# Latent blocks of a PEER mixer: each pick's 128x128 diagonal matmul becomes two of 64x64 on quarters of the array

## The chip, the cores and the metric

One NeuronCore of one Trainium2 chip runs the whole program; the metric is the device time of one execution in microseconds. The engines are TensorE (PE, with its weight loads as PEld), VectorE (DVE), ScalarE (ACT), GpSimd (POOL) and SyncE (SP); transfers run on 16 DMA engines that all queues share.

## The reference

Two transformer layers (DEPTH = 2) of width 1024 over 384 tokens: 128 context tokens and 256 latent ones. Each layer mixes tokens (attention, Fourier, neighbourhood attention, pooling), and then runs a PEER mixer: every token picks 16 of 16,384 experts for each of 8 heads, and

```
a = einsum('td,tkd->tk', x, u[idx])                      # 128 picks k per token t
y = einsum('tk,tkd->td', g * gelu(a), v[idx])            # d = 1024
```

where `idx` are each token's own experts and `g` a softmax over the 16 picks of a head. So every token reads 128 rows of `u` and 128 rows of `v`, 4 KB each, in f32. This PEER part fills most of the time.

## The kernel before, in words

The 384 tokens are NB = 3 blocks of 128, one token to a partition: block 0 is the context, blocks 1 and 2 the latents. In a layer the token mixer runs first; then the PEER part handles the blocks one after another, 128 picks a block, in 32 groups of four. For one pick of a block:

- POOL gathers the picked row of `u` for each of 128 tokens into slot m of `u_rows` (L458), and the row of `v` into slot m of `v_rows` (L464). There are four slots of each (m = 0 to 3), so a slot is used again every fourth pick. Before a gather into a slot POOL waits until the slot is free: `u_free` counts DVE's dot products, `v_free` the picks that PE has finished. POOL issues in a fixed order: u of the next group's pick m, then v of this group's pick m, m by m; before each group it copies the four indices into `cur` (L447).
- DVE takes the dot product of the `u` rows with the block's activations (L989).
- After four dots ACT applies the gelu (L763), DVE multiplies by the softmax weight (L996), and ACT writes four 128x128 matrices `diag` that hold the weight of a token on the diagonal (L767). It writes `diag[m]` when PE has finished the pick that used it last.
- PE multiplies `diag[m]` into `v_rows[m]` and adds to the accumulator y in PSUM: two f32 matmuls of 128x512, one for each half of the 1024 columns (L1373). An f32 matmul stands in the trace as two MATMUL records, each with a weight load, so a pick has four. The last of them raises `v_free`.

At the end of a block DVE reads y, multiplies by the gate and adds it to x (`update`, L1003); for blocks 0 and 1 that stands behind the first group of dots of the next block, for block 2 at the end of the layer. Between blocks ACT takes the exponentials of the next block's softmax (`weights_exp`, L699), and DVE divides them (`shares`) ahead of the block's first dot product.

In layer 0 PE also computes layer 1's adaLN map in between: for every 16 picks eight matmuls on `ada_tile` (L1062) and two small ones (L1068). In block 0 PE also makes the queries and key scores from which the top experts are found; in blocks 1 and 2 it has picks and the map alone. The slots, the counts of the semaphores and the program order of each engine are written out by hand; nothing is scheduled by a compiler. In blocks 1 and 2 the instructions of PE, ACT, DVE and POOL run in hardware loops over 16 picks.

Of the kernel before, what the change touches and what calls it, by code (L numbers as in the profile page):

```python
# [12 lines left out]
D = 1024  # L13
# [98 lines left out]
def program(nc, ins, outs):  # L112
    with ExitStack() as ctx:
# [13 lines left out]
        ps_y = [ps_turn, ps_top, ps_turn]  # L127
        ps_row = [ps_pt, ps_sc[0], ps_sc[1]]
# [93 lines left out]
        product = hT[:].rearrange("p k n -> p (k n)")[:, 0:D]  # L222

# [103 lines left out]
        y_cleared = sem("y_cleared")  # L327
# [164 lines left out]
        def _(act):  # L492
# [59 lines left out]
            for l in range(DEPTH):  # L552
# [183 lines left out]
                for b in range(NB):  # L736
# [54 lines left out]
        def _(dve):  # L791
# [41 lines left out]
            for l in range(DEPTH):  # L833
# [142 lines left out]
                for b in range(NB):  # L976
# [68 lines left out]
        def _(pe):  # L1045
# [56 lines left out]
            for l in range(DEPTH):  # L1102
# [251 lines left out]
                for b in range(NB):  # L1354
# [8 lines left out]
                    for half in range(2):  # L1363
                        M.matmul(y[:, half * 512:(half + 1) * 512], zeros[:], zero_by[:, half * 512:(half + 1) * 512],
                                 start=True, stop=True, skip_group_check=True)

                    def group(base, g):
                        first = turn * PICKS + base * (BODY * GROUP) + g * GROUP
                        for m in range(GROUP):
                            pe.wait_ge(diag_ready, first + m + 1)  # L1370
                            pe.wait_ge(v_landed[m], (turn * (PICKS // SLOTS) + base * BODY + g + 1) * 16)
# [32 lines left out]
                    if b == 0:  # L1404
                        for i in range(ITS):
                            iteration(i)
                    else:
                        with pe.Fori(0, ITS) as i:
                            iteration(i)
# [79 lines left out]
```

## Time and profile before

| | |
|---|---|
| median of 3 runs | 3200.74 us (3194.46 to 3222.13) |
| the profiled execution | span 3216.6 us from its first to its last instruction; the page gives no other time of it |
| PE, DVE, ACT, POOL busy | 75%, 49%, 18%, 56% of the span |
| bytes moved | 911.56 MB, of which the gathers 810.02 MB |
| first and last matmul on the picks, layer 0 | 411.5 to about 852 us (context block), 862 to 1260 (latent block 1), 1270 to 1672 (latent block 2) |
| the same, layer 1 | 1968 to 2399, 2409 to 2806, 2815 to 3205 |

A timeline row gives the start, the time taken, engine, line, operation, what it writes and reads, how many instructions were merged, and in brackets the engine's idle time before it with what ended it. Rows of PE are modelled at their ends: a 128x512 record is drawn as 592 ns, while records that follow each other start 429 ns apart. PEclk is the clock that TensorE was granted: 1.00 is 2.4 GHz, 0.50 is 1.2 GHz. "DMA" in the rows by stretch is the mean busy share of the 16 DMA engines.

### The profile page before, as it was taken

Reading aid. Unit: us, or ns where it says so; the run is one execution under the profiler, and the core shown is the slowest. Engines: PE = TensorE matmul, PEld = TensorE weight load, DVE = VectorE, ACT = ScalarE, POOL = GpSimd, SP = SyncE. Lnnn points to the kernel's source line nnn. Section 1 sums busy time; section 2 is a strip of 40 time slices with the busy share of each in tenths; the row PEclk is TensorE's granted clock in tenths of the full one; section 3 lists DMA queues with packets and bytes.
Section 4 is the critical chain, followed back from the end, with each engine's and each line's share of the span. In section 5 each row is a group of like instructions: output and inputs, shape, how many; then the busy total and the mean of one; then the engine's idle time right before and its main releaser. Section 6 shows DMA issues by size and latency. Waiting matters only on the chain.

```text
span 3216.6 us, 28330 instructions
## 1 busy us (share of the span) xinstructions
PE 2414.2 (75%) x6859; PEld 1120.4 (35%) x6859; DVE 1573.3 (49%) x3852; ACT 566.0 (18%) x1553; POOL 1805.3 (56%) x1795
## 2 busy tenths in 40 slices
PE   6999777887777777777759987778766666676665
PEld 2565633443222222222227565333322222222222
DVE  0013556688543656434341245567864456644344
ACT  0223221212111111111112412112111111111111
POOL 3000155666677777677750004656667777677775
PEclk8998899999999998899999899989999999999999
DMA  8630479999999998999972017988899999899997
GB/s 260 197 97 14 131 281 325 334 329 331 328 362 360 348 363 316 350 355 359 366 272 79 32 44 245 321 299 320 299 321 340 339 339 332 309 354 332 333 337 287
DMA packets 319503, 911.56 MB, mean 283 GB/s; under 512 B 28577, under 2 KB 119989, under 8 KB 319285
## 3 DMA queue, kind: packets, MB, share of 16 engines
q0 software_dynamic: 222976, 810.02, 69.8%
q1 hardware_dynamic: 93108, 92.31, 8.9%
q10 hardware_dynamic: 3328, 8.20, 0.7%
q8 instruction: 36, 0.59, 0.1%
q14 instruction: 55, 0.44, 0.0%
HBM read 908.06 MB, written 2.36 MB: 283 GB/s over the span
## 4 chain that ended last, share of the span: by engine, by line
DMA 28%; PE 26%; issue 18%; POOL 14%; DVE 9%; ACT 2%; POOLq 1%; PEld 1%; ACTq 0%; DVEq 0%; SPq 0%; PEldq 0%; another core or an unknown queue 0%
DMA room<-in_peer_v_dram,cur 20%; PE ps L1373 11%; POOL room L458 7%; POOL room L464 7%; DMA room<-in_peer_u_dram,cur 6%; DVE junk L989 4%; PE ps L1127 3%; PE ps L1306 3%; DMA ring<-in_w_ada_dram 2%; PE ps L1286 2%; PE ps L1156 1%; PE ps L1233 1%; PE ps L1259 1%; ACT hT L539 1%; DVE best_i L935 1%
## 5 line engine op out<-in xcount | busy, mean ns | idle before, releaser
L1373 PE MATMUL ps<-room,diag 128*128 128x512 f32 x3072 | 1577.1, 648 | 677.7 <-DMA room<-in_peer_v_dram,cur 655.8
L989 DVE CUSTOM_DVE_ANT_0 junk<-room,h 128x1024 f32<-128x1024 f32 x768 | 941.5, 1226 | 963.6 <-DMA room<-in_peer_u_dram,cur 930.4
L458 POOL DMA_INDIRECT room<-in_peer_u_dram,cur x768 | 890.7, 1160 | 525.7 <-issue 193.7
L1373 PEld LDWEIGHTS ps<-room,diag 128*128 128x128 f32 x3072 | 567.0, 201 | 1648.5 <-issue 1338.1
L464 POOL DMA_INDIRECT room<-in_peer_v_dram,cur x768 | 811.9, 1057 | 291.3 <-issue 222.4
L447 POOL COPY cur<-idx 128x4 uint32 (+1 forms) x192 | 66.9, 348 | 561.5 <-DVE idx L921 560.7
L763 ACT ACTIVATE gelu<-dots 128x4 f32<-128x4 f32 x192 | 39.4, 205 | 1705.0 <-DVE dots L989 1543.1
L767 ACT ACTIVATE diag<-ident,weight 128x128 f32<-128x128 f32 x768 | 264.2, 393 | 195.4 <-PE ps L1373 107.1
L1306 PE MATMUL ps<-hT,ring 128*128 128x384 f32 (+2 forms) x512 | 149.4, 446 | 0.0
L1306 PEld LDWEIGHTS ps<-hT,ring 128*128 128x128 f32 x512 | 92.3, 190 | 57.5 <-issue 11.5
L1127 PE MATMUL ps<-ring,hT 128*128 128x256 f32 x480 | 109.9, 389 | 2.2 <-PE ps L1127 1.2
L1062 PE MATMUL ps<-ring,silu_c 128*2 128x256 f32 x384 | 89.1, 393 | 23.2 <-DMA ring<-in_w_ada_dram 21.6
L877 DVE TENSOR_REDUCE nmax<-ps 128x1 f32<-128x384 f32 (+1 forms) x48 | 22.5, 469 | 157.4 <-PE ps L1233 137.2
L1127 PEld LDWEIGHTS ps<-ring,hT 128*128 128x128 f32 x480 | 92.7, 196 | 18.2 <-issue 5.0
L1286 PE MATMUL ps<-ring,mixT 128*128 128x256 f32 x288 | 72.9, 415 | 22.0 <-DVE junk L964 21.2
L1062 PE MATMUL ps<-ada_tile,silu_c 128*2 128x256 f32 x384 | 86.8, 379 | 0.0
L996 DVE TENSOR_TENSOR weight<-gelu,gw 128x4 f32<-128x4 f32 x192 | 31.2, 163 | 100.9 <-ACT gelu L763 96.2
L1286 PEld LDWEIGHTS ps<-ring,mixT 128*128 128x128 f32 x288 | 59.7, 210 | 33.4 <-DVE junk L964 22.8
L989 DVE DVE_READ_ACCUMULATOR2_ANT dots<- 128x1 f32 x768 | 62.8, 82 | 0.0
L1062 PEld LDWEIGHTS ps<-ring,silu_c 128*2 128x2 f32 x384 | 32.7, 87 | 76.2 <-DMA ring<-in_w_ada_dram 24.9
L841 DVE TENSOR_TENSOR ada<-ada_raw 128x96 f32<-128x96 f32 x2 | 0.5, 258 | 103.8 <-ACT ada_raw L533 103.8
L1062 PEld LDWEIGHTS ps<-ada_tile,silu_c 128*2 128x2 f32 x384 | 30.7, 85 | 57.8 <-issue 13.1
(179 smaller groups left out, 1540.0 us busy)
## 6 DMA issues: line engine op xcount, KB each, us to landing
ring<-in_w_ada_dram SPq DMA_DIRECT2D x24, 1024.0 KB
ada_tile<-in_w_ada_dram SPq DMA_DIRECT2D x24, 1024.0 KB
ring<-in_w_in_dram SPq DMA_DIRECT2D x14, 1024.0 KB
ring<-in_peer_wq_dram SPq DMA_DIRECT2D x14, 1024.0 KB
room<-in_peer_u_dram,cur POOLq DMA_INDIRECT x768
room<-in_peer_v_dram,cur POOLq DMA_INDIRECT x768
ring<-in_w_out_dram SPq DMA_DIRECT2D x6, 1024.0 KB
ln_g<-in_ln_g_dram ACTq DMA_DIRECT2D x4, 512.0 KB, 4.0
```

The costliest lines, as they stand in the source:

```text
L447: ins_ = nc.gpsimd.tensor_copy(cur[:, g % BODY, :], idx[:, step % 2, bass.ds(base * BODY * GROUP + g * GROUP, GROUP)] if not isinstance(ba ...
L458: nc.gpsimd.indirect_dma_start(u_rows[:, m, :], None, table_u, bass.IndirectOffsetOnAxis(cur[:, g % BODY, m:m + 1], 0)).then_inc(u_landed[ ...
L464: nc.gpsimd.indirect_dma_start(v_rows[:, m, :], None, table_v, bass.IndirectOffsetOnAxis(cur[:, g % BODY, m:m + 1], 0)).then_inc(v_landed[ ...
L539: ins_ = nc.scalar.activation(hT[:, k, b * P:(b + 1) * P], ps_turn[:, k * P:(k + 1) * P], ACT.Identity, bias=ada[:, sh + k, stream(b):stre ...
L763: nc.scalar.activation(gelu[:], dots[:], ACT.Gelu).then_inc(gelu_ready, 1)
L767: nc.scalar.activation(diag[:, m, :], ident[:], ACT.Copy, scale=weight[:, m:m + 1]).then_inc(diag_ready, 1)
L989: V.tensor_tensor_reduce(out=junk[:], in0=u_rows[:, m, :], in1=h2[:, b, :], scale=1.0, scalar=0.0, op0=ALU.mult, op1=ALU.add, accum_out=do ...
L1062: ins_ = M.matmul(ps_row[s][0:2, 0:WT], silu_c[:, :, k], w[:, k, :], start=(k == 0), stop=(k == KC - 1))
L1127: ins_ = M.matmul(out[:, 0:WT], hT[:, k, b * P:(b + 1) * P], w[:, k, :], start=(k == 0), stop=(k == KC - 1))
L1286: ins_ = M.matmul(ps_sc[(b * OUT_T + j) % 2][:, 0:WT], mixT[:, k, b * P:(b + 1) * P], ws[j][:, k, :], start=(k == 0), stop=(k == KC - 1))
L1306: ins_ = M.matmul(to[:, lo:hi], w[:, k, half * P:(half + 1) * P], hT[:, k, lo:hi], start=(k == 0), stop=(k == KC - 1))
L1373: ins_ = M.matmul(y[:, half * 512:(half + 1) * 512], diag[:, m, :], v_rows[:, m, half * 512:(half + 1) * 512], start=False, stop=True, ski ...
```

## The change

For the latent blocks (b = 1 and 2, both layers) the matmuls of a pick change; the context block keeps the old code.

- A diagonal 128x128 matrix has only two 64x64 blocks that are not zero. Each half (512 columns) of a pick is now two matmuls of 64x64 by 64x512. For an even pick m the upper block goes from rows 0-63 to PSUM partitions 0-63 and the lower one from rows 64-127 to partitions 64-127, as before. For an odd pick the upper block writes partitions 64-127 and the lower one 0-63, of a second accumulator `y_swap` (PSUM banks 2 and 3). So the four matmuls of an even and an odd pick name four different quarters of the array.
- PE handles picks in pairs: it waits for the `diag` and the `v` rows of both before the first matmul of either. `v_free` is raised for the two picks in the second half of the pair.
- At the end of a latent block ACT waits for the last pick of the block, copies `y_swap` to SBUF (`swapped`, a free part of hT) and only then goes on to `weights_exp`. PE waits for that copy, and adds the swapped halves back into y with four matmuls of 64x64 by 64x512. DVE's `update` waits for these (`y_whole`).
- Two more zeroing matmuls at the start of a latent block, for `y_swap`.
- PE's hardware loop over 16 picks in the latent blocks is written out.

```diff
+                    if b > 0:
+                        act.wait_ge(v_free, (step + 1) * PICKS + SLOTS)
+                        st.give(nc.scalar.copy(swapped, y_swap), swap_copied)
                     if b + 1 < NB:
                         weights_exp(step + 1)
...
                         dve.wait_ge(v_free, (last + 1) * PICKS + SLOTS)
+                        if b > 0:
+                            st.take(y_whole)
                         st.step(V.tensor_tensor(product, ps_y[b], gate[:, stream(b), :], ALU.mult), y_free)
...
+                        for pair in range(GROUP // 2):
+                            for m in (2 * pair, 2 * pair + 1):
+                                pe.wait_ge(diag_ready, first + m + 1)
+                                pe.wait_ge(v_landed[m], landed)
                             for half in range(2):
-                                ins_ = M.matmul(y[:, half * 512:(half + 1) * 512], diag[:, m, :],
-                                                v_rows[:, m, half * 512:(half + 1) * 512], start=False, stop=True,
-                                                skip_group_check=True)
-                            ins_.then_inc(v_free, 1)
+                                c = slice(half * 512, (half + 1) * 512)
+                                for m in (2 * pair, 2 * pair + 1):
+                                    for lo in (0, 64):
+                                        to = lo if m % 2 == 0 else 64 - lo
+                                        ins_ = M.matmul((y if m % 2 == 0 else y_swap)[to:to + 64, c], diag[lo:lo + 64, m, lo:lo + 64],
+                                                        v_rows[lo:lo + 64, m, c], start=False, stop=True, skip_group_check=True)
+                                    if half == 1:
+                                        ins_.then_inc(v_free, 1)
...
-                        with pe.Fori(0, ITS) as i:
-                            iteration(i)
+                    for i in range(ITS):
+                        iteration(i)
+                    if b > 0:
+                        st.take(swap_copied)
+                        for half in range(2):
+                            for lo in (0, 64):
+                                ins_ = M.matmul(y[64 - lo:128 - lo, half * 512:(half + 1) * 512], ident[lo:lo + 64, lo:lo + 64],
+                                                swapped[lo:lo + 64, half * 512:(half + 1) * 512], start=False, stop=True,
+                                                skip_group_check=True)
+                        ins_.then_inc(y_whole, 1)
```

PE at the start of latent block 2 of layer 0, one group of four picks, before (`room` holds the rows of v; an f32 matmul is one row here and two records in the trace):

```order
L1364 MATMUL ps<-dftL,zeros 128x512 [waits y_free]
L1364 MATMUL ps<-dftL,zeros 128x512
...
L1373 MATMUL ps<-room,diag 128x512 [waits v_landed0]
L1373 MATMUL ps<-room,diag 128x512
...
L1373 MATMUL ps<-room,diag 128x512 [waits v_landed1,diag_ready]
L1373 MATMUL ps<-room,diag 128x512
...
L1373 MATMUL ps<-room,diag 128x512 [waits v_landed2,diag_ready]
L1373 MATMUL ps<-room,diag 128x512
```

The same place with the change, from the last picks of block 1 to the first of block 2 (`hT` holds the swapped copy):

```order
L1401 MATMUL ps<-room,diag 64x512 [waits diag_ready,v_landed3,v_landed2]
L1401 MATMUL ps<-room,diag 64x512 x7
L1438 MATMUL ps<-hT,ident 64x512 [waits swap_copied]
L1438 MATMUL ps<-hT,ident 64x512 x3
L1373 MATMUL ps<-dftL,zeros 128x512 [waits y_free]
L1376 MATMUL ps<-dftL,zeros 128x512
L1373 MATMUL ps<-dftL,zeros 128x512
L1376 MATMUL ps<-dftL,zeros 128x512
L1401 MATMUL ps<-room,diag 64x512 [waits diag_ready,v_landed1,v_landed0]
L1401 MATMUL ps<-room,diag 64x512 x7
```

A pick's own wait and two matmuls became one wait for two landings and eight matmuls for two picks; the fold stands between the blocks.

ACT at the end of latent block 1 of layer 0, before:

```order
L767 ACTIVATE diag<-ident,weight 128x128 [waits v_free] x2
L532 REGISTER_ALU
L533 ISA [waits col_done]
L533 COPY ada_raw<-ps 128x4
L777 REGISTER_ALU
L777 COMPARE_AND_BRANCH
L699 ACT_TABLE_LOAD
L699 ACTIVATE gw<-gw 128x128 [waits gexp_in]
```

and with the change:

```order
L537 COPY ada_raw<-ps 128x4
L781 REGISTER_ALU
L781 COMPARE_AND_BRANCH
L785 COPY hT<-ps 128x1024 [waits v_free]
L703 ACT_TABLE_LOAD
L703 ACTIVATE gw<-gw 128x128 [waits gexp_in]
```

The copy, with its wait for the block's last pick, now stands ahead of the exponentials of the next block.

## Rows read from the trace of the kernel before

**Rows 1.** The page, part 1: busy time, share of the span, instructions.
```profile
PE 2414.2 (75%) x6859; PEld 1120.4 (35%) x6859; DVE 1573.3 (49%) x3852; ACT 566.0 (18%) x1553; POOL 1805.3 (56%) x1795
```
**Rows 2.** By stretch, the four latent blocks: busy us by engine, clock, DMA share, GB/s.
```profile
870.00:1250.00 380.00, 284.90 (x639) 102.72 (x637) 197.46 (x409) 54.59 (x168) 273.53 (x270) 0.94 0.96 355
1280.00:1660.00 380.00, 280.60 (x633) 102.53 (x632) 155.01 (x271) 53.58 (x165) 276.36 (x268) 0.93 0.97 357
...
2415.00:2790.00 375.00, 242.77 (x482) 84.33 (x483) 196.10 (x407) 50.62 (x153) 280.46 (x270) 0.98 0.94 337
2820.00:3190.00 370.00, 249.99 (x483) 86.85 (x482) 156.45 (x274) 50.62 (x153) 276.04 (x268) 0.95 0.95 341
```
**Rows 3.** The page, part 5: busy us, mean ns; idle before, and its main releaser.
```profile
L1373 PE MATMUL ps<-room,diag 128*128 128x512 f32 x3072 | 1577.1, 648 | 677.7 <-DMA room<-in_peer_v_dram,cur 655.8
...
L464 POOL DMA_INDIRECT room<-in_peer_v_dram,cur x768 | 811.9, 1057 | 291.3 <-issue 222.4
```
**Rows 4.** Timeline, layer 1, latent block 2: PE, four picks back to back.
```profile
3195.59 7.15 PE L1373 MATMUL ps<-room,diag 128*128 128x512 f32 x16 [1.43 <-DMA room<-in_peer_v_dram,cur]
```
**Rows 5.** Waits of POOL: latent blocks of layer 0 first, then of layer 1.
```profile
POOL room L464 <- PE ps L1373: 23.4, 35, 2.3
...
POOL room L464 <- PE ps L1373: 5.4, 16, 0.8
```
**Rows 6.** Timeline, layer 1, block 1: v gathers into slot 0, matmuls of slot 1.
```profile
2491.47 0.95 POOL L464 DMA_INDIRECT room<-in_peer_v_dram,cur  x1 [0.30 <-issue]
...
2500.44 1.96 PE L1373 MATMUL ps<-room,diag 128*128 128x512 f32 x4 [1.07 <-DMA room<-in_peer_v_dram,cur]
...
2504.11 0.95 POOL L464 DMA_INDIRECT room<-in_peer_v_dram,cur  x1 [0.31 <-issue]
...
2513.21 1.95 PE L1373 MATMUL ps<-room,diag 128*128 128x512 f32 x4 [1.06 <-DMA room<-in_peer_v_dram,cur]
...
2515.46 1.10 POOL L464 DMA_INDIRECT room<-in_peer_v_dram,cur  x1 [0.30 <-PE ps L1373]
```
**Rows 7.** Timeline, layer 0, block 2: v gathers into slot 2, matmuls of slot 3.
```profile
1398.29 0.94 POOL L464 DMA_INDIRECT room<-in_peer_v_dram,cur  x1 [0.30 <-issue]
...
1408.76 1.96 PE L1373 MATMUL ps<-room,diag 128*128 128x512 f32 x4 [0.59 <-DMA room<-in_peer_v_dram,cur]
...
1411.10 0.97 POOL L464 DMA_INDIRECT room<-in_peer_v_dram,cur  x1 [0.30 <-issue]
...
1419.62 1.96 PE L1373 MATMUL ps<-room,diag 128*128 128x512 f32 x4 [0.55 <-DMA room<-in_peer_v_dram,cur]
...
1423.23 1.03 POOL L464 DMA_INDIRECT room<-in_peer_v_dram,cur  x1 [0.30 <-issue]
...
1432.23 1.95 PE L1373 MATMUL ps<-room,diag 128*128 128x512 f32 x4 [0.60 <-DMA room<-in_peer_v_dram,cur]
...
1434.57 1.01 POOL L464 DMA_INDIRECT room<-in_peer_v_dram,cur  x1 [0.30 <-issue]
```
**Rows 8.** Timeline of PE in the token mixer: matmuls on halves and quarters of the array.
```profile
230.35 0.38 PE L1195 MATMUL ps<-poolL,room 128*64 128x256 f32 x1
230.36 0.43 PE L1193 MATMUL ps<-poolP,room 128*64 128x128 f32 x2
...
235.44 1.51 PE L1207 MATMUL ps<-room,wp 64*64 64x384 f32 x8
```
**Rows 9.** By stretch, columns as in Rows 2: a fall of the granted clock.
```profile
2482.20:2485.60 3.40, 1.41 (x4) 0.51 (x4) 1.23 (x2) 0.46 (x2) 2.62 (x3) 0.98 0.93 320
2485.60:2489.00 3.40, 3.08 (x5) 1.02 (x4) 1.23 (x2) 0.00 (x0) 2.14 (x3) 0.52 1.01 406
```
**Rows 10.** Line L548: ACT's copy of a 128x1024 PSUM tile, ns min/median/max.
```profile
L548 ACT COPY gate<-ps x8: 1012/1012/1012, 207.1 to 1963.9; 128x1024 f32<-128x1024 f32 x8
```
**Rows 11.** Timeline, layer 0, from latent block 1 to 2: ACT's exponentials, DVE's first dot.
```profile
1254.64 0.31 ACT L699 ACTIVATE gw<-gw 128x128 f32<-128x128 f32 x1
...
1260.18 1.23 DVE L989 CUSTOM_DVE_ANT_0 junk<-room,h 128x1024 f32<-128x1024 f32 x1 [2.51 <-DMA room<-in_peer_u_dram,cur]
```

More of the change, by code:

```diff
@@ L326, in program @@
         diag_ready = sem("diag_ready")
-        y_cleared = sem("y_cleared")
+        swap_copied = sem("swap_copied")
+        y_whole = sem("y_whole")
         y_free = sem("y_free")
@@ L1365, in _ @@
                                  start=True, stop=True, skip_group_check=True)
+                        if b > 0:
+                            M.matmul(y_swap[:, half * 512:(half + 1) * 512], zeros[:], zero_by[:, half * 512:(half + 1) * 512],
+                                     start=True, stop=True, skip_group_check=True)
                     def group(base, g):
                         first = turn * PICKS + base * (BODY * GROUP) + g * GROUP
-                        for m in range(GROUP):
-                            pe.wait_ge(diag_ready, first + m + 1)
-                            pe.wait_ge(v_landed[m], (turn * (PICKS // SLOTS) + base * BODY + g + 1) * 16)
-                            for half in range(2):
-                                ins_ = M.matmul(y[:, half * 512:(half + 1) * 512], diag[:, m, :],
-                                                v_rows[:, m, half * 512:(half + 1) * 512], start=False, stop=True,
-                                                skip_group_check=True)
-                            ins_.then_inc(v_free, 1)
+                        landed = (turn * (PICKS // SLOTS) + base * BODY + g + 1) * 16
@@ new lines, in group @@
+                        if b == 0:
+                            for m in range(GROUP):
+                                pe.wait_ge(diag_ready, first + m + 1)
+                                pe.wait_ge(v_landed[m], landed)
+                                for half in range(2):
+                                    ins_ = M.matmul(y[:, half * 512:(half + 1) * 512], diag[:, m, :],
+                                                    v_rows[:, m, half * 512:(half + 1) * 512], start=False, stop=True,
+                                                    skip_group_check=True)
+                                ins_.then_inc(v_free, 1)
+                            return
@@ new lines, in group @@
+                        for pair in range(GROUP // 2):
+                            for m in (2 * pair, 2 * pair + 1):
+                                pe.wait_ge(diag_ready, first + m + 1)
+                                pe.wait_ge(v_landed[m], landed)
+                            for half in range(2):
+                                c = slice(half * 512, (half + 1) * 512)
[5 more added lines that the diff above has]
+                                    if half == 1:
+                                        ins_.then_inc(v_free, 1)
@@ L1402, in iteration @@
                                 next_map(i, g)
-                    if b == 0:
-                        for i in range(ITS):
-                            iteration(i)
-                    else:
-                        with pe.Fori(0, ITS) as i:
-                            iteration(i)
+                    for i in range(ITS):
+                        iteration(i)
+                    if b > 0:
+                        st.take(swap_copied)
+                        for half in range(2):
+                            for lo in (0, 64):
+                                ins_ = M.matmul(y[64 - lo:128 - lo, half * 512:(half + 1) * 512], ident[lo:lo + 64, lo:lo + 64],
+                                                swapped[lo:lo + 64, half * 512:(half + 1) * 512], start=False, stop=True,
+                                                skip_group_check=True)
+                        ins_.then_inc(y_whole, 1)
 _INS = ["x_prompt", "x_sample", "cache_attn_k", "cache_attn_v", "cache_na_k", "cache_na_v", "c", "c_ctx", "w_ada", "b_ada",
```

2 lines of the change are left out of this document (added).

## The prediction

> **What bounds the kernel now.** I read the page's busy times first: PE leads with 75% [rows 1], but the page models the ends of matmuls, so this number alone says little. The rows by stretch come next, for the four latent blocks that the change touches: there the DMA engines are busy 0.94 to 0.97 and PE's clock is granted at 0.93 to 0.98 [rows 2]. The costliest groups show that PE stands idle for 677.7 us ahead of the pick matmuls, 655.8 of them until a gather of v lands [rows 3]. So PE waits for data, and the data waits for POOL: in the timeline one gather follows the other with a gap of 0.30 us [rows 6, 7], and of the 291.3 us of idle time before v gathers most ends with nothing but the issue itself [rows 3]. The reader should see a stream that POOL and the DMA engines pace, at about 12.2 us for four picks, and PE as a consumer with time to spare.
>
> What PE does to that stream goes through the four v slots. POOL waited for PE ahead of v gathers for 23.4 us in the latent blocks of layer 0 and 5.4 us in those of layer 1 [rows 5], some of that being the plain gap. These 28.8 us are all that a faster release of the slots could give back directly.
>
> **PE's own cost.** Four picks back to back take 7.15 us, 1.79 a pick, or 0.43 us for each of its four records [rows 4]. With the change a pick has eight records of the same 512 columns. If four quarters run at once, a pair (16 records) takes 4 x 0.43 = 1.72 us, half of before. Two at a time is shown: eight records of 64x64 on two quarters, 384 columns each (0.32 us by the same rate), take 1.51 us, where one after the other would be 2.6 [rows 8]. Different data on two column halves is shown too: the second half's first matmul (L1193 at 230.36) starts 0.01 us behind the first half's third record [rows 8]. All four at once no row shows; I take 1.72 as both halvings are there, with 3.44 (two at a time) and 6.88 (none) as the far end.
>
> **The slot that waits for its neighbour.** An even pick's slot now comes free only after the odd pick's rows have landed and the pair is through. This is the term that decides. In layer 1 the v gather into slot 0 is issued at 2491.47 and 2504.11; slot 1's matmuls, where the pair could begin, start at 2500.44 and 2513.21, so 8.97 and 9.10 us later; slot 0 was issued again 12.64 and 11.35 us after its last issue [rows 6]. A pair of 1.72 us and POOL's 0.30 make a loop of 10.99 and 11.12: it fits. In layer 0 slots 2 and 3 give 10.36, 8.52 and 9.00 against 12.81, 12.13 and 11.34 [rows 7]; with 2.02 more, 12.38, 10.54 and 11.02 fit as well. The odd slot is released no later than before.
>
> **The clock.** This holds only at 2.4 GHz. Before, PE worked 1.79 us in every 3.07 or so and kept a clock of 0.93 to 0.98 [rows 2, 4]. Where it did less, the clock fell: in the 3.4 us from 2482.20 it ran four records (0.98 granted), and the next 3.4 us were granted 0.52, that is nearly all at 1.2 GHz [rows 9]. With the change PE would work 1.72 us in every 6.1 us in one piece and stand idle for the rest. I expect the low clock for most of the latent blocks. A pair then takes 3.44 us and the loop is 3.74 us longer than the neighbour's start:
>
> - layer 1: 12.71 and 12.84 against 12.64 and 11.35; together 1.56 us late in two groups, 0.78 a group, 25 us in 32 groups, 50 for both blocks.
> - layer 0: 14.10, 12.26 and 12.74 against 12.81, 12.13 and 11.34; 2.82 us late in three groups, 0.94 a group, 30 us a block. The map's 16 records of 256 columns also run at half speed there, 3.4 us more for every 16 picks, at most 27 us a block; a pair hides most of it, and I take 10. That makes 80 for both blocks.
>
> POOL cannot hide these 130 us: it issues in order, so the u gathers behind a late v gather are late too. Some comes back, since with fewer gathers under way the DMA engines (0.94 to 0.97 busy) land rows earlier, and some pairs will meet a fast clock. As an estimate I keep three quarters, 98 us; the bounds are 0 (the clock stays) and 130.
>
> **Ends of the blocks.** ACT's exponentials for latent block 2 began at 1254.64, and DVE's first dot at 1260.18, 5.54 us later, of which 2.51 were idle: the steps between need 3.03 us [rows 11]. Now the copy of 1.01 us [rows 10] waits for the last pick (about 1260), then comes a table load and the exponentials: the first dot moves to between 1264 and 1266, and as POOL cannot issue u rows into slots that DVE has not read, the stream stands for 4 to 6 us; I take 5, once a layer. At the end of a layer the copy (1.01) and the fold (four matmuls, two at a time, 1.72 or 3.44 us) stand on the path to `update`: 2.7 to 4.5, I take 3.5. Between blocks 1 and 2 the fold lies under the first dots. Together 2 x 8.5 = 17.
>
> **At nothing.** The two extra zeroing matmuls run while PE waits for the first rows of a block; the longer, written-out code of PE has PE's idle 677.7 us [rows 3] as cover, and could cost some us if fetching it were late; `diag` is written later for even picks, but ACT has a whole group's time for it.
>
> **Sum.** 98 + 17 = 115 us. Against the profiled span of 3216.6 that is 3332; this execution was 16 us above the median of the runs, so against 3200.74 I forecast **3315 us**.
>
> **Rivals.**
> 1. The clock stays (20%). If four busy quarters keep the clock where it was, all loops fit, and what is left is the ends (14) and now and then a late pair, 0 to 20: 3215 to 3235, about 3225. It decides at a pair of some 2.2 us: below that hardly any loop in rows 6 and 7 is late. For it speaks that the array is as full as before while it works; against it that a row with four records in 3.4 us lost the clock, and here there will be stretches with none.
> 2. The quarters do not overlap as hoped (12%). If the two records of a matmul must start in order ahead of the next quarter's, each matmul costs 0.43 us and a pair 8 x 0.43 = 3.44 at the full clock. PE is then as busy as before, 56%, and the clock mostly stays; that alone gives the same 130 us. At a clock of 0.85 three pairs in ten cost 6.88, 1.03 us more a group, 132 us in 128 groups: 130 + 132 + 17 puts it at 3480; from 3400 on. Against it: the second column half overtook records of the first [rows 8]. The Trainium skill ("TensorE: Matmul & The Clock Gate", Part 3, The mechanism) states that matmuls start and end strictly in program order, without reordering; by that rule this rival would be the forecast. The trace does not agree: L1193 of the second half, which stands behind all six records of the first half, started when three of these were still to come.
> 3. No overlap at all (4%): 6.88 us a pair against 6.1 of stream, 64 pairs in four blocks, 200 us and more; 3400 to 3700.
> 4. Not slower (8%): slots that come free sooner take POOL's 28.8 us of waits [rows 5] away. With the ends that nets 3186. It needs the odd landing to follow the even one closely, within a pair's saved time, and the rows show 2.5 to 3.0 us between them. To win over 1% POOL's issues would also have to shorten: their mean is 1057 ns [rows 3] against 0.94 for the shortest [rows 7].
>
> The Trainium skill ("TensorEngine Tiling (Array Packing)", Overview) gives four independent tiles for 64x64 and a speedup of up to 2 for each halved dimension. Taken as the time of the kernel's PE work it would promise a gain; by rows 3 PE's work is not what the stream waits for.
>
> **Range and chances.** The forecast's own case (56%) runs from 3250 to 3370. To hold 8 in 10 the range takes in rival 1 and the lower part of rivals 2 and 3: 3205 to 3420. One per cent, 32 us, is about what can be told from no change: faster by more 5% (a part of rival 4), within it 20% (rival 1 and the rest of 4), slower 75%.
>
> **What would show it.** The profile after should show the four quarters' records starting within some ns of each other; a granted clock of 0.5 to 0.7 in the latent blocks; POOL's waits for PE ahead of v gathers grown from 28.8 us to about 100 or more; longer latent blocks, the most in layer 0; a DVE wait for ACT at the start of block 2. The forecast is wrong if the clock stays above 0.9 with pairs of 1.72 us, if the v waits do not grow, or if PE runs back to back through the latent blocks.

## The result, and the profile after

The changed kernel takes 3405.76 us (median; 3396.28 to 3413.24) against 3198.93 us for the kernel before on the same chip: ratio 1.0626, 95% interval 1.0576 to 1.0676, so 207 us slower. Its profiled span is 3398.7 us, 182 above the profiled span of before (that one lies 18 above the median of before, this one 7 below its own). The forecast was 3315, with a range of 3205 to 3420: slower, as expected, and inside the range, but the loss is nearly twice the 115 us of the sum.

PE's busy time on the page, against [rows 1]:

```profile
PE 2238.3 (66%) x8955; PEld 969.9 (29%) x8955; DVE 1575.0 (46%) x3852; ACT 570.5 (17%) x1557; POOL 1818.2 (53%) x1795
```

The four latent blocks, columns as in [rows 2]: span, busy time of PE, PEld, DVE, ACT and POOL, granted clock, DMA share, GB/s.

```profile
870.00:1250.00 380.00, 206.43 (x1016) 57.75 (x1012) 182.39 (x383) 50.11 (x154) 248.70 (x248) 0.67 0.92 322
1330.00:1700.00 370.00, 202.66 (x956) 56.78 (x956) 135.95 (x237) 44.18 (x142) 247.50 (x235) 0.67 0.92 323
2500.00:2880.00 380.00, 183.12 (x876) 45.56 (x880) 181.08 (x371) 45.86 (x138) 259.06 (x249) 0.62 0.88 306
2950.00:3320.00 370.00, 192.90 (x864) 47.21 (x864) 146.42 (x254) 46.85 (x142) 254.76 (x247) 0.61 0.90 312
```

The clock fell from the range 0.93 to 0.98 to the range 0.61 to 0.67, and the stream itself became slower: 306 to 323 GB/s where it was 337 to 357. The two groups of the page's part 5 that answer to [rows 3], and then POOL's waits for PE ahead of v gathers in the latent blocks of layer 0 and of layer 1, which answer to [rows 5]:

```profile
L1401 PE MATMUL ps<-room,diag 64*64 64x512 f32 x4096 | 856.1, 976 | 850.8 <-DMA room<-in_peer_v_dram,cur 835.7
L468 POOL DMA_INDIRECT room<-in_peer_v_dram,cur x768 | 818.2, 1065 | 446.3 <-issue 211.8
```

```profile
POOL room L468 <- PE ps L1401: 95.0, 55, 5.1
...
POOL room L468 <- PE ps L1401: 93.6, 63, 6.0
```

PE waits even longer for v than before (835.7 us ahead of the latent picks alone), and POOL now waits for PE for 188.6 us where it was 28.8 (some 36 over the whole blocks, whose ends [rows 5] leave out). Each waits for the other: that is the loop of a slot.

The timeline of layer 1, block 1, shows it. First PE's pairs:

```profile
2601.97 3.69 PE L1401 MATMUL ps<-room,diag 64*64 64x512 f32 x16 [6.50 <-DMA room<-in_peer_v_dram,cur]
2607.19 1.95 PE L1401 MATMUL ps<-room,diag 64*64 64x512 f32 x16 [1.53 <-DMA room<-in_peer_v_dram,cur]
2615.66 3.69 PE L1401 MATMUL ps<-room,diag 64*64 64x512 f32 x16 [6.52 <-DMA room<-in_peer_v_dram,cur]
2620.83 1.95 PE L1401 MATMUL ps<-room,diag 64*64 64x512 f32 x16 [1.48 <-DMA room<-in_peer_v_dram,cur]
```

and then POOL's gathers of v into slots 0, 1 and 0 again:

```profile
2606.47 1.55 POOL L468 DMA_INDIRECT room<-in_peer_v_dram,cur  x1 [0.99 <-PE ps L1401]
...
2609.57 0.95 POOL L468 DMA_INDIRECT room<-in_peer_v_dram,cur  x1 [0.30 <-issue]
...
2620.15 1.41 POOL L468 DMA_INDIRECT room<-in_peer_v_dram,cur  x1 [1.12 <-PE ps L1401]
```

Read it as a circle. Slot 0 is issued at 2606.47. Its pair can start only when slot 1 has landed, and starts 9.19 us later (2615.66). PE has been idle for 6.52 us by then and runs this pair at 1.2 GHz: 3.69 us. POOL issues slot 0 again at 2620.15, 4.49 us after the pair's start. The circle takes 13.68 us, where a group took about 12.5 before. The second pair of this group comes after an idle time of 1.5 us and runs at 2.4 GHz (1.95 us). Over the four blocks, without the first and last group of each, 193 of 240 pairs ran at the low clock for most of their time: they took over 2.0 us from the start of the first record to the start of the last, where a pair takes 1.36 us at the full clock and 2.61 at the low one. The groups last 13.5 to 14.2 us on the mean of a block (12.3 to 12.7 before). By the semaphore events of the trace 233 of the 240 pairs started less than 0.25 us behind the last landing of their rows (0.14 on the mean), so it is these rows that a pair waits for, and not ACT's `diag`.

The four quarters do run together. In 0.04 us at the start of the first pair four records begin, here at the low clock (columns as above):

```profile
861.66:861.70 0.04, 0.03 (x4) 0.04 (x5) 0.04 (x1) 0.00 (x0) 0.04 (x1) 0.50 0.75 307
```

At the block ends, layer 0 first: ACT's copy and exponentials, and DVE, which waits for them; then the fold (PE) and `update` (DVE) at the end of layer 1. They answer to [rows 10, 11].

```profile
1294.24 1.01 ACT L785 COPY hT<-ps 128x1024 f32<-128x1024 f32 x1 [8.77 <-PE ps L1401]
...
1296.57 0.31 ACT L703 ACTIVATE gw<-gw 128x128 f32<-128x128 f32 x1
...
1297.01 0.29 DVE L959 TENSOR_REDUCE gsum<-gw 128x8 f32<-128x128 f32 x1 [8.12 <-ACT gw L703]
...
3385.55 1.93 PE L1438 MATMUL ps<-hT,ident 64*64 64x512 f32 x8 [1.15 <-ACT hT L785]
3387.60 1.23 DVE L1012 TENSOR_TENSOR hT<-ps,gate 128x1024 f32<-128x1024 f32 x1 [17.14 <-PE ps L1438]
```

### The profile page after: what moved, and what is told of

Same layout as the page of the kernel before. It is cut to its first block, busy times and chain, and to the rows that moved or that the text cites. A ratio compares the mean times of both kernels' runs of the same rounds, so it can differ in the third digit from the quotient of the medians.

```text
span 3398.7 us, 31916 instructions
## 1 busy us (share of the span) xinstructions
PE 2238.3 (66%) x8955; PEld 969.9 (29%) x8955; DVE 1575.0 (46%) x3852; ACT 570.5 (17%) x1557; POOL 1818.2 (53%) x1795
## 4 chain that ended last, share of the span: by engine, by line
PE 32%; DMA 27%; issue 17%; POOL 13%; DVE 8%; ACT 2%; POOLq 1%; PEld 1%; ACTq 0%; DVEq 0%; SPq 0%; PEldq 0%
DMA room<-in_peer_v_dram,cur 21%; PE ps L1401 10%; POOL room L462 7%; PE ps L1387 6%; POOL room L468 5%; PE ps L1315 4%; DMA room<-in_peer_u_dram,cur 4%; PE ps L1136 3%; DVE junk L996 3%; DMA ring<-in_w_ada_dram 2%; PE ps L1295 2%; PE ps L1165 1%; PE ps L1242 1%; PE ps L1268 1%; ACT hT L543 1%
## 5 line engine op out<-in xcount | busy, mean ns | idle before, releaser
L1401 PE MATMUL ps<-room,diag 64*64 64x512 f32 x4096 | 856.1, 976 | 850.8 <-DMA room<-in_peer_v_dram,cur 835.7
L1387 PE MATMUL ps<-room,diag 128*128 128x512 f32 x1024 | 515.5, 645 | 181.6 <-DMA room<-in_peer_v_dram,cur 163.7
L1401 PEld LDWEIGHTS ps<-room,diag 64*64 64x64 f32 x4096 | 212.5, 195 | 1454.5 <-issue 1382.0
L1387 PEld LDWEIGHTS ps<-room,diag 128*128 128x128 f32 x1024 | 193.7, 202 | 483.8 <-issue 442.6
L1071 PE MATMUL ps<-ada_tile,silu_c 128*2 128x256 f32 x384 | 93.8, 401 | 0.0
## 6 DMA issues: line engine op xcount, KB each, us to landing
ada_tile<-in_w_ada_dram SPq DMA_DIRECT2D x24, 1024.0 KB, 12.5
```

Source lines behind the costliest of these rows:

```text
L1071: ins_ = M.matmul(ps_row[s][0:2, 0:WT], silu_c[:, :, k], w[:, k, :], start=(k == 0), stop=(k == KC - 1))
L1401: ins_ = M.matmul((y if m % 2 == 0 else y_swap)[to:to + 64, c], diag[lo:lo + 64, m, lo:lo + 64], v_rows[lo:lo + 64, m, c], start=False, st ...
```

## The experiments

Theory A: the low clock makes the pair too long for the circle. Theory B: the wait for the neighbour's rows is the loss, whatever the clock. Theory C: the small matmuls or the longer code of PE cost it. The table collects all runs. "Gaps" is POOL's idle time before v gathers beyond the plain 0.30 us, added up over the four latent blocks from the timeline; "low" counts pairs, of the same 240, that ran at 1.2 GHz for most of their time (for the old matmuls of run 4, over 3.6 us from the first start to the last); "over before" is against the runs of before on the same chip. The extra matmuls of some runs go to a bank that nobody reads; no run leaves work out.

| kernel | clock, 870 to 1250 us | gaps, us | low | over before, us | ratio (95%) |
|---|---|---|---|---|---|
| before | 0.94 | 36 | | | |
| changed | 0.67 | 193 | 193 | +207 | 1.0626 (1.0576 to 1.0676) |
| 1 extra work behind the pair | 0.89 | 157 | 60 | +156 | 1.0495 (1.0457 to 1.0533) |
| 2 four quarters on one pick | 0.67 | 36 | | +7 | 1.0010 (0.9980 to 1.0041) |
| 3 the same, extra work | 0.92 | 25 | | +3 | 1.0008 (0.9985 to 1.0031) |
| 4 old matmuls, pair wait | 0.85 | 183 | 97 | +171 | 1.0539 (1.0504 to 1.0575) |
| 5 extra work spread, two a pair | 0.86 | 160 | 89 | +164 | 1.0491 (1.0430 to 1.0552) |
| 6 v gathers of a pair together | 0.72 | 100 | 162 | +89 | 1.0262 (1.0205 to 1.0320) |
| 7 before, with 6's order | 0.90 | 49 | | +8 | 1.0025 (0.9993 to 1.0057) |
| 8 before, PE's loop written out | 0.96 | 28 | | +8 | 1.0022 (0.9995 to 1.0049) |
| 9 extra work spread, three a pair | 0.94 | 112 | 32 | +116 | 1.0351 (1.0317 to 1.0385) |
| 10 both 6 and extra work | 0.92 | 83 | 48 | +55 | 1.0166 (1.0135 to 1.0197) |
| 11 as 2, exponentials first | 0.64 | 37 | | +0.4 | 1.0004 (0.9978 to 1.0030) |

**1. Extra work behind each pair.**

```diff
                                     if half == 1:
                                         ins_.then_inc(v_free, 1)
+                            if base > 0:
...
+                                for _ in range(3):
+                                    M.matmul(ps_y[b - 1][:, 0:512], ident[:], zero_by[:, 0:512], start=True, stop=True, skip_group_check=True)
```

> The change with three extra 128x512 f32 matmuls into a free PSUM bank behind each pair of picks (from the second sixteen picks of a latent block on), whose only purpose is to keep PE at work; their result is not used. Theory A (the low clock makes the pair too long, 3.44 us in place of 1.72): granted clock in the latent blocks back at 0.9 or more, POOL's waits for PE ahead of v gathers back from 189 us to under 60, time 3215 to 3260 us. Theory B (the wait for the neighbour's landing costs whatever the clock): clock up, but the waits stay above 130 us and the time above 3350. Theory C (the 64x64 form itself or the longer code costs): 3390 or more, as the extra work only adds.

Measured 3358.75 us: 51 us better than the changed kernel, 156 worse than before. POOL's waits fell only to this:

```profile
POOL room L468 <- PE ps L1401: 125.1, 72, 4.8
```

The run is not clean: 61 of the 240 pairs start straight behind the three extra matmuls (2.84 us), and the clock of 0.86 to 0.89 stays below the 0.9 that A asked for. It speaks against A's value, but it can't decide.

**2. Four quarters on one pick.** No pair: the first 512 columns of a pick go to the two diagonal quarters and `y`, the second 512 to the swapped quarters and a one-bank `y_swap`, behind the pick's own wait.

```diff
-                        for pair in range(GROUP // 2):
-                            for m in (2 * pair, 2 * pair + 1):
-                                pe.wait_ge(diag_ready, first + m + 1)
-                                pe.wait_ge(v_landed[m], landed)
+                        for m in range(GROUP):
+                            pe.wait_ge(diag_ready, first + m + 1)
+                            pe.wait_ge(v_landed[m], landed)
...
+                                    to = lo if half == 0 else 64 - lo
+                                    out_ = y[to:to + 64, c] if half == 0 else y_swap[to:to + 64, 0:512]
...
+                            ins_.then_inc(v_free, 1)
```

> The four quarters serve one pick: its first half of the columns goes through the two diagonal quarters into y, its second half through the two others into the swapped bank, so that no pick waits for another; the fold at the end is for the second half alone. Theory A: PE's work is as sparse as in the change, so the clock stays low (0.5 to 0.7), a pick takes 0.86 us at 2.4 GHz and 1.72 at 1.2 GHz, not longer than the 1.79 of before; POOL's v waits fall to 30 us or less and the time to 3195 to 3225 (ends of blocks 10 to 15 us). Theory B: the same, as there is no neighbour to wait for. Theory C: 3350 or more, as the form and the code length are those of the change.

Measured 3210.21 us, the time of before. The clock is as low as in the changed kernel, or lower, and the stream is as full as in [rows 2]:

```profile
870.00:1250.00 380.00, 241.98 (x1136) 52.45 (x1136) 199.59 (x417) 55.41 (x173) 271.25 (x272) 0.67 0.97 359
...
2500.00:2780.00 280.00, 172.45 (x736) 29.82 (x736) 156.57 (x350) 36.20 (x115) 205.07 (x200) 0.55 0.93 338
```

POOL's waits for PE are 54.7 us, not the 30 expected, but 98 times the plain 0.30 us are in them, and the gaps are those of before. So neither the 64x64 form nor the written-out code nor the low clock costs anything by itself that can be told (at most some 13 us by the interval). C falls, and A in its plain form with it.

**3. The same with one extra 128x512 matmul behind each pick.**

> As the one-pick version, with one extra 128x512 f32 matmul into a free bank behind each pick (unused) to keep the clock: PE's work per pick is 0.86 + 0.86 us, as long as before. Theory A: clock above 0.9, slots free 0.9 us earlier than before, POOL's v waits under 15 us, time 3190 to 3220; against the one-pick version a gain of at most 20 us. If v slots were what paces the kernel, it would be clearly below 3170.

Measured 3206.25 us at a clock of 0.92 (POOL's waits for PE 23.7 us, expected under 15). A pick's eight records now mostly take 1.09 us, where four took 1.96 before [rows 6]:

```profile
2521.85 1.09 PE L1400 MATMUL ps<-room,diag 64*64 64x512 f32 x8 [1.40 <-DMA room<-in_peer_v_dram,cur]
```

Where each pick's slot is released alone, 0.67 or 0.92 makes no difference that can be told.

**4. The kernel before, with only the wait for both picks.**

```diff
                         for m in range(GROUP):
-                            pe.wait_ge(diag_ready, first + m + 1)
-                            pe.wait_ge(v_landed[m], (turn * (PICKS // SLOTS) + base * BODY + g + 1) * 16)
+                            for k in ((m, m + 1) if b > 0 and m % 2 == 0 else () if b > 0 else (m,)):
+                                pe.wait_ge(diag_ready, first + k + 1)
+                                pe.wait_ge(v_landed[k], (turn * (PICKS // SLOTS) + base * BODY + g + 1) * 16)
```

> The kernel before with one thing changed: in the latent blocks PE waits for the v rows and diag of both picks of a pair before the even pick's matmuls; the matmuls stay 128x128, each pick raises its own count. Theory A: at 2.4 GHz the even slot's loop is 9.05 + 1.79 + 0.30 = 11.1 us against some 12.2 of the stream, so it fits; PE works 3.58 us in one piece of every 6.1, and where that costs clock (0.75 to 0.95 granted) some pairs are late: 3205 to 3260 us. Theory B: 3300 or more with the clock still above 0.9.

Measured 3373.76 us: the wait alone, with the old 128x128 matmuls, makes 171 us, against 207 for the whole change. That is B's time, though not at the clock above 0.9 that B named. The rows are POOL's waits (the context blocks included; 194.1 us of them in the latent ones), and a pair of eight records, followed by the next pair, with the issue that it released:

```profile
POOL room L464 <- PE ps L1374: 220.2, 157, 6.2
```

```profile
2622.93 10.04 PE L1374 MATMUL ps<-room,diag 128*128 128x512 f32 x16 [4.30 <-DMA room<-in_peer_v_dram,cur]
...
2627.49 1.33 POOL L464 DMA_INDIRECT room<-in_peer_v_dram,cur  x1 [2.56 <-PE ps L1374]
```

The even slot is issued 4.56 us after the pair's start, as in the changed kernel (4.49), since its own four records take as long as the pair's four steps. The clock is higher here (0.85), and still 152 of the 168 us of gaps ahead of the even slots' gathers stand behind the 97 pairs, of 240, that ran at the low clock. B has the larger part, and yet the clock seems to have one.

**5. Extra work spread: one matmul when the even rows have landed, one behind the pair.**

```diff
                                 pe.wait_ge(v_landed[m], landed)
+                                if base > 0 and m % 2 == 0:
...
+                                    M.matmul(ps_y[b - 1][:, 0:512], ident[:], zero_by[:, 0:512], start=True, stop=True, skip_group_check=True)
...
+                            if base > 0:
+                                M.matmul(ps_y[b - 1][:, 0:512], ident[:], zero_by[:, 0:512], start=True, stop=True, skip_group_check=True)
```

> The changed kernel, plus two extra 128x512 matmuls for each pair from the second 16 picks of a latent block on, into a bank nobody reads: one as soon as the even pick's rows have landed, ahead of the wait for the odd pick, and one behind the pair. Neither lies ahead of a pair whose rows are there, if the odd rows land over 0.9 us after the even ones (mostly 2.5 to 3.0). Theory A (the low clock makes the pair too long for its loop): granted clock of the latent blocks over 0.85, nearly all pairs 1.79 us; from the issue of v into slot 0 to the pair 9.2 us as in the changed kernel, then some 2.5 us to the next issue, 11.9 in all against a group of 12.5: POOL's waits for PE ahead of v gathers fall from 188.6 us to under 70, and the time to 3230 to 3275 us. Theory B (the even slot waits for its neighbour, and that costs most of it at any clock): waits over 120 us, time 3320 to 3370 us, as in the run with extra work behind the pair alone.

Measured 3366.14 us, POOL's waits 143.1: B's values. But 89 of 240 pairs still ran at the low clock, and 118 of the 149 us of gaps ahead of even slots stand behind them, so this run too left part of A untested.

**6. The two v gathers of a pair one behind the other.** POOL's order in the latent blocks of the changed kernel becomes u0 u1 v0 v1 u2 u3 v2 v3.

```diff
-                            for m in range(GROUP):
-                                if ahead:
-                                    gather_u(base, g + 1, m)
-                                gather_v(base, g, m)
+                            for pair in range(GROUP // 2):
+                                two = (2 * pair, 2 * pair + 1)
+                                for m in two if ahead and b > 0 else ():
+                                    gather_u(base, g + 1, m)
+                                for m in two:
...
+                                    gather_v(base, g, m)
```

> The changed kernel, with POOL's order in the latent blocks changed from u0 v0 u1 v1 u2 v2 u3 v3 to u0 u1 v0 v1 u2 u3 v2 v3, so that the two gathers of v that a pair waits for are issued one behind the other. Theory B: the odd rows land 1.2 to 1.5 us sooner after the even slot was issued, so that its loop at the low clock is 9.2 - 1.3 + 4.5 = 12.4 us against a group of 12.5: most of the loss goes although the clock stays at 0.6 to 0.7: POOL's waits for PE ahead of v gathers 30 to 90 us, time 3235 to 3290 us. Theory A's clock alone: the pair still takes 3.4 to 3.7 us; if its length and not the distance of the two landings were what counts, the time would stay over 3350 us.

Measured 3290.90 us: 118 of the 207 us are gone, with the clock still at 0.67 to 0.72. The wait row and some pairs:

```profile
POOL room L468 <- PE ps L1405: 110.5, 70, 4.9
```

```profile
2600.04 3.39 PE L1405 MATMUL ps<-room,diag 64*64 64x512 f32 x16 [2.88 <-DMA room<-in_peer_v_dram,cur]
2606.22 2.76 PE L1405 MATMUL ps<-room,diag 64*64 64x512 f32 x16 [2.79 <-DMA room<-in_peer_v_dram,cur]
2611.83 3.69 PE L1405 MATMUL ps<-room,diag 64*64 64x512 f32 x16 [2.85 <-ACT diag L775]
2617.87 3.41 PE L1405 MATMUL ps<-room,diag 64*64 64x512 f32 x16 [2.35 <-DMA room<-in_peer_v_dram,cur]
```

On the mean of a block the odd rows land 1.4 to 1.5 us after the even ones (3.2 to 3.4 in the changed kernel), and 7.4 to 8.0 us after the even slot's issue (8.9 to 9.3). With 4.49 us to the next issue the circle at the low clock is 11.9 to 12.5 us, about the length of a group before, so most of it fits. The distance of the two landings is shown to be a cause. The waits (110.5) stayed above the 30 to 90 expected, and the time lies 0.9 us above the forecast.

**7. The kernel before with this order.**

> The kernel before (no pairs, 128x128 matmuls), with POOL's order of the run before (u0 u1 v0 v1 u2 u3 v2 v3) in the latent blocks: what this order costs or brings by itself. Both theories: within 15 us of the kernel before, 3185 to 3220 us. If it is faster or slower by more, that part of the run before is not the pairs' own.

Measured 3209.83 us: the order by itself brings nothing and costs nothing that can be told (at most 18 us by the interval), so run 6's gain is the pairs' own.

**8. The kernel before with PE's loop written out** (`for i in range(ITS)` in place of `pe.Fori`).

> The kernel before with PE's loop over the latent blocks written out, as the change has it, and nothing else. All theories: within 10 us of the kernel before (3190 to 3213 us). Theory C (the longer code of PE is fetched late and costs part of the loss): over 3225 us, with idle time of PE that ends with nothing but the issue.

Measured 3210.43 us. The interval leaves room for a cost of some 16 us at most, and the profiled span is 3189.2.

**9. Extra work as in 5, but two matmuls between the landings and one behind the pair.**

> The changed kernel plus three extra 128x512 matmuls for each pair from the second 16 picks of a latent block on, into a bank nobody reads: two as soon as the even pick's rows have landed (1.7 us, against 3.2 to 3.5 between the two landings) and one behind the pair. In the earlier runs the waits of POOL for PE lie nearly all behind pairs that ran at the low clock (182 of 185 us in the changed kernel), but with fewer such pairs (a third) the waits only fell to 149 us. Theory A+B (it takes both: an even slot that waits 9 us for its neighbour, and a pair at the low clock behind it): with the clock over 0.9 and fewer than 15% of the pairs at the low one, the waits fall under 90 us and the time to 3240 to 3310 us. Theory B alone (the neighbour's landing costs it, and the low clock merely goes with the late landings): waits stay over 120 us and the time over 3320 us.

Measured 3316.77 us, 7 us above what A and B together allowed and below what B alone did. The clock is up, and the row of waits is just within the first forecast (under 90):

```profile
870.00:1250.00 380.00, 299.86 (x1358) 99.55 (x1354) 188.71 (x396) 51.93 (x160) 267.85 (x257) 0.94 0.94 334
...
2500.00:2880.00 380.00, 283.01 (x1258) 91.28 (x1255) 192.49 (x409) 46.80 (x147) 268.80 (x259) 0.97 0.91 322
```

```profile
POOL room L468 <- PE ps L1406: 88.0, 47, 4.4
```

This row is too low: 33.4 us more are put down to DVE's dots, but 24 of these 28 issues start some 0.8 us behind the end of the pair that held their slot, as a release by PE does. The gaps fall from 193 to 112.

So with PE kept busy the loss falls from 207 to 116 us, though the neighbour's wait is unchanged (the odd rows land 8.9 to 9.4 us after the even slot's issue) and the extra matmuls can only delay pairs. The clock is shown to be a cause as well. What remains is not the low clock alone. Of the 103 us of gaps ahead of even slots, 40 stand behind the 32 pairs at the low clock, 16 behind 33 pairs at the full clock that started straight behind an extra matmul, and 48 behind the other 175, which ran mostly at the full clock as soon as their rows had landed. One of these, on slot 2 of layer 0, block 1, with the issues before and after it:

```profile
1201.32 0.94 POOL L468 DMA_INDIRECT room<-in_peer_v_dram,cur  x1 [0.30 <-issue]
...
1212.51 1.95 PE L1406 MATMUL ps<-room,diag 64*64 64x512 f32 x16 [1.66 <-DMA room<-in_peer_v_dram,cur]
...
1215.32 1.04 POOL L468 DMA_INDIRECT room<-in_peer_v_dram,cur  x1 [1.73 <-PE ps L1406]
```

The rows land late (11.19 us to the start), and the circle takes 14.00 us at the full clock.

**10. Both: the order of 6, one matmul between the landings, two behind the pair.**

> The changed kernel with both remedies: POOL's order u0 u1 v0 v1 u2 u3 v2 v3 in the latent blocks (3291 us by itself), and three extra 128x512 matmuls a pair, one between the two landings and two behind the pair. The loop of an even slot is then 7.5 us to the odd landing, 0.14 to the start, 1.36 to the last record and some 1.6 to the next issue, 10.6 us, and 12.0 at the low clock, against a group of 12.3. Theory A+B: waits of POOL for PE ahead of v gathers within 25 us of the kernel before (28.8), time 3215 to 3240 us, that is the ends of the blocks alone. Theory B alone: as in the run with POOL's order alone, 3260 to 3300 us, since the landings are as far apart.

Measured 3256.27 us, between the two values; the waits too (85.4 us, expected at most 54). The four corners, each against before on its own chip, are +207 (far apart, low clock), +116 (far, high), +89 (near, low) and +55 (near, high). Some 16 of the last 55 are block ends, if these cost what they do in the changed kernel; of the gaps left ahead of even slots, 52 of 75 us stand behind the 48 pairs at the low clock. Whether they ran slowly because their rows came late, or were late because they ran slowly, these runs don't tell.

**11. One pick on four quarters, exponentials ahead of ACT's copy.** The code lines are those that differ from run 2.

```diff
+                    if b + 1 < NB:
+                        weights_exp(step + 1)
                     if b > 0:
                         act.wait_ge(v_free, (step + 1) * PICKS + SLOTS)
                         st.give(nc.scalar.copy(swapped[:, 0:512], y_swap[:, 0:512]), swap_copied)
-                    if b + 1 < NB:
-                        weights_exp(step + 1)
```

> Four quarters on one pick, as in the second run, with ACT's exponentials for the next block ahead of its copy of the second accumulator. All theories: the stream as before; DVE no longer waits for ACT at the start of a latent block that follows one (4 us of it between blocks 1 and 2 of each layer in the changed kernel). What is left of the block ends is the copy and the fold of one half at the end of each layer, 2 to 3 us: 3195 to 3212 us, not to be told from the kernel before (3202).

Measured 3201.63 us, the time of before (3201.24). ACT's exponentials now end before the last picks, and block 2's first v gather follows its first u gather by 9.2 and 8.7 us instead of 12.7 and 13.3 in the changed kernel. Of the forms with 64x64 matmuls it lies nearest to before, though its interval overlaps those of runs 2 and 3, and it is no gain: the stream does not wait for PE's work.

## Why the prediction was right in kind and short in size

- **What bounds.** Right: a stream paced by gathers, and PE with time to spare. Run 3 shows it: most picks take 1.09 us where they took 1.96, their slots are released that much sooner, and the time stays.
- **Four quarters at once.** Right: 16 records in four steps, 1.95 us a pair at 2.4 GHz, with four starting inside 0.04 us. The condition of rival 2 did not hold: the second quarter's first record starts ahead of the first quarter's second. The Trainium skill ("TensorE: Matmul & The Clock Gate", Part 3, The mechanism) states that matmuls neither start nor end out of order. Taken for whole matmuls, the changed kernel agrees: the four start in program order, within 0.02 us. The kernel before does not: there a matmul of the second column half started ahead of an earlier one of the first [rows 8].
- **The clock.** Right: 0.61 to 0.67 against the forecast 0.5 to 0.7.
- **The slot that waits for its neighbour.** The right term, and the one that was too small. The time from pair start to POOL's next issue was priced at 3.44 + 0.30 = 3.74 us at the low clock and 1.72 + 0.30 = 2.02 at the full one. The last record was cut short at its successor's distance, and the release was taken to be free, 0.30 us being only the gap between two issues. The trace of before shows the price, four records on PE and the issue of POOL that waited for them:

```profile
1247.62 1.96 PE L1373 MATMUL ps<-room,diag 128*128 128x512 f32 x4 [0.60 <-DMA room<-in_peer_v_dram,cur]
...
1250.39 0.94 POOL L464 DMA_INDIRECT room<-in_peer_v_dram,cur  x1 [1.62 <-PE ps L1373]
```

  From the start 2.77 us, 0.81 of them behind the drawn end of the matmuls. In the changed kernel it is 2615.66 + 3.69 = 2619.35 to 2620.15, 0.80 us: the same at both clocks. Run 9 has 36 such releases behind pairs at the full clock; from the start of the pair to the issue they take 2.75 us (median), not 2.02. The Trainium skill ("Perfetto Trace Analysis", Per-engine timelines) says that a matmul's end in the trace is an estimate, and that the acknowledgement of its writes and the spreading of the semaphore lie behind it; the 0.80 us behind the drawn end agree.

  One reading of the prediction is off as well: in [rows 7] the first distance is 1408.76 - 1398.29 = 10.47 us, not 10.36, which adds some 2 us to its 130. With 4.49 in place of 3.74, and 10.47, its own working gives: layer 1, 13.46 and 13.59 against 12.64 and 11.35, 1.53 us a group, 98 us for both blocks; layer 0, 14.96, 13.01 and 13.49 against 12.81, 12.13 and 11.34, 1.73 us a group, 55 a block and 65 with the map, 130 for both. Together 228 in place of 130, and three quarters of it 171. Measured: the blocks, from their first u gather to their last v gather, are 37, 49, 44 and 43 us longer, 173 in all, 8 of which belong to the start of block 2: 165. An error of 0.75 us in 128 groups is 96 us, and three quarters of that is 72; 67 are missing (165 against 98). With the block ends (16, below) this is the difference of the two profiled spans, 182 us; the other 25 of the 207 are how the two profiled executions lie to their medians.
- **The quarter that comes back.** An estimate without a row behind it, and it held (165 of 228), which may be luck. On the mean of a block the rows land up to 0.8 us sooner after their issue for even picks and at most 0.4 for odd ones, and 47 of 240 pairs did not run mostly at the low clock; the runs don't part the two.
- **It fits at 2.4 GHz.** This step failed. The prediction put the circle of a full-clock pair at 11.0 to 11.1 us. With 9.19 us to the start and the release as measured it is 9.19 + 2.76 = 11.95 us, against groups of 12.3 to 12.7: the margin is half a microsecond, and a landing that is later than that makes the stream wait. What makes single landings late is not shown. Run 9 bounds the price: with the clock at 0.94 it is still 116 us over before, some 16 of them block ends. Of its gaps 48 us stand behind full-clock pairs that no extra matmul delayed, 16 behind those that one did, and 40 behind pairs at the low clock. So the 3225 us of rival 1 (the clock stays) are not borne out where its condition was all but met.
- **Longest in layer 0.** Wrong: 86 us there, 87 in layer 1. The 10 us a block that were taken for the map do not show as a difference, and no run tells them apart.
- **Block ends.** Right: 17 forecast. Block 2 of each layer starts its v gathers 3.4 and 4.3 us later (5 taken), and from the last record on the picks it takes 5.2 us more to the first pick of the next layer and 3.3 to the end of the span (3.5 taken): 16.
- **At nothing.** Right: the written-out code (run 8), and the zeroing, behind which PE stood idle for 9.4 us or more before the first pair of each latent block.
- **Not slower.** What spoke against it held: the odd rows land 3.3 us after the even ones. And in run 3, where slots do come free sooner, the gaps fall from 36 to 25 us, but nothing comes back in the time that can be told (+3 us). In run 2 most picks ran at the low clock, took 1.98 us and so came free no sooner than before.

## What to carry to other kernels

Before work is batched behind one wait, close the circle of the buffer that waits longest: from its issue to the last landing, to the end of the work at the clock that this idle time leaves, and to the re-issue, with the release read from a pair of rows in which one engine really waited for the other. If that circle is not clearly shorter than the period of the stream, the batch slows the stream, however fast the work has become; bring the landings of a batch together, or release each buffer alone. Faster work on an engine that waits for data buys nothing, and its longer idle times can take the clock.

## What the runs showed of the hardware

- The release of a slot from PE to POOL takes 0.80 us behind the drawn end of the last matmul, at 2.4 and at 1.2 GHz alike: it is the median of 112 waits behind pairs at the low clock in the changed kernel, and of 36 behind pairs at the full clock in run 9.
- In the rows of the changed kernel PE starts a pair at 1.2 GHz (3.69 us) after 6.5 us of idle time, and the next one, after 1.5 us, at 2.4 GHz (1.95 us). The two pairs of a group ran at different levels in 47 of 120 groups, and both at the low one in 73: the mean of 0.61 to 0.67 is made of stretches at either level. The idle time just ahead of a pair does not tell its level alone, since 17 pairs at the low clock came behind 1 to 2 us of it. In run 2 picks of 1.98 us, with idle times of 0.6 to 2.2 us between them, ran at 1.2 GHz one after another:

```profile
2520.06 1.98 PE L1400 MATMUL ps<-room,diag 64*64 64x512 f32 x8 [2.22 <-DMA room<-in_peer_v_dram,cur]
2523.02 1.98 PE L1400 MATMUL ps<-room,diag 64*64 64x512 f32 x8 [0.97 <-DMA room<-in_peer_v_dram,cur]
2525.57 1.99 PE L1400 MATMUL ps<-room,diag 64*64 64x512 f32 x8 [0.57 <-DMA room<-in_peer_v_dram,cur]
```
